# Segments as the smaller of two running sums, squares of the norm on ScalarE, and a new order of work

**Profiler page.** The page is one execution under the profiler, slowest core; times in us unless marked ns, Lnnn a source line. Parts: engine busy times, 40 slices in busy tenths (PEclk is TensorE's granted clock), DMA queues, the critical chain, the costliest instruction groups (busy, mean ns, idle before and its releaser), DMA issues.

```text
span 1539.0 us, 13720 instructions
## 1 busy us (share of the span) xinstructions
PE 1326.4 (86%) x4368; PEld 689.2 (45%) x4368; DVE 1072.2 (70%) x2665; ACT 379.4 (25%) x1007; POOL 660.8 (43%) x541
## 2 busy tenths in 40 slices
PE   8999989997778888888888988888888888789877
PEld 4556874443334444444444444444443434444433
DVE  3546898786777767677776776778677776767754
ACT  2114262121212222222222222222222222222221
POOL 0001135543455545445455444554544544554441
PEclk9999999999999999999999999999999999989998
DMA  7740069999999999999999999999999999999995
GB/s 254 195 166 1 28 255 408 408 421 417 419 421 415 422 421 409 421 413 411 421 421 406 412 421 408 422 415 412 399 422 421 418 422 401 423 416 414 408 421 225
DMA packets 88044, 570.80 MB, mean 371 GB/s; under 512 B 10115, under 2 KB 15524, under 8 KB 21540
## 3 DMA queue, kind: packets, MB, share of 16 engines
q0 software_dynamic: 73728, 536.90, 84.8%
q1 hardware_dynamic: 14244, 33.03, 6.4%
HBM read 566.23 MB, written 3.67 MB: 370 GB/s over the span
## 4 chain that ended last, share of the span: by engine, by line
DMA 51%; PE 33%; DVE 10%; ACT 3%; issue 2%; POOL 1%; SPq 0%; DVEq 0%; ACTq 0%; POOLq 0%
DMA arena<-in_experts_du_dram,arena 50%; PE ps L1374 21%; PE ps L1142 5%; DVE arena L965 5%; PE ps L1313 2%; ACT arena L571 1%; PE ps L1348 1%; DVE arena L977 1%; ACT arena L560 1%; POOL wide L389 1%; PE ps L1129 1%; PE ps L1165 0%; DVE arena L862 0%; PE ps L1157 0%; ACT arena L435 0%
## 5 line engine op out<-in xcount | busy, mean ns | idle before, releaser
L1374 PE MATMUL ps<-arena 128*128 128x512 f32 x1588 | 764.1, 629 | 119.7 <-ACT arena L571 119.5
L389 POOL DMA_INDIRECT arena<-in_experts_du_dram,arena x409 | 515.7, 1261 | 484.3 <-PE ps L1374 409.4
L1374 PEld LDWEIGHTS ps<-arena 128*128 128x128 f32 x1588 | 315.6, 203 | 535.5 <-issue 378.9
L965 DVE CUSTOM_DVE_ANT_0 arena<-arena,wide 128x1024 f32<-128x1024 f32 x204 | 246.8, 1224 | 120.9 <-DMA arena<-in_experts_du_dram,arena 120.0
L965 DVE CUSTOM_DVE_ANT_0 arena<-arena 128x1024 f32<-128x1024 f32 x205 | 248.1, 1225 | 112.4 <-DMA arena<-in_experts_du_dram,arena 111.4
L1374 PE MATMUL ps<-wide,arena 128*128 128x512 f32 x412 | 213.6, 644 | 71.3 <-ACT arena L571 71.0
L560 ACT ACTIVATE arena<-arena 128x4 f32<-128x4 f32 (+2 forms) x133 | 27.3, 205 | 929.6 <-DVE arena L965 929.6
L389 POOL DMA_INDIRECT wide<-in_experts_du_dram,arena x103 | 127.5, 1238 | 206.6 <-PE ps L1374 184.3
L571 ACT ACTIVATE arena<-ident,arena 128x128 f32<-128x128 f32 x500 | 160.6, 390 | 47.6 <-DVE arena L977 47.6
L1374 PEld LDWEIGHTS ps<-wide,arena 128*128 128x128 f32 x412 | 77.7, 199 | 172.7 <-ACT arena L571 94.4
L1142 PE MATMUL ps<-arena 128*128 128x512 f32 x192 | 83.2, 593 | 0.0
(11 more groups left out here) (181 smaller groups left out, 987.8 us busy)
## 6 DMA issues: line engine op xcount, KB each, us to landing
arena<-in_w_in_blocks_dram SPq DMA_DIRECT2D x16, 512.0 KB, 10.3
arena<-in_experts_du_dram,arena POOLq DMA_INDIRECT x409, 13.7
wide<-in_w_query_dram SPq DMA_DIRECT2D x5, 1024.0 KB, 9.8
wide<-in_w_out_dram SPq DMA_DIRECT2D x1, 4096.0 KB, 17.8
h<-in_x_dram SPq DMA_DIRECT2D x4, 512.0 KB, 9.2
arena<-in_w_query_dram SPq DMA_DIRECT2D x2, 1024.0 KB, 7.1
wide<-in_experts_du_dram,arena POOLq DMA_INDIRECT x103, 13.2
arena<-in_x_t_dram SPq DMA_DIRECT2D x3, 512.0 KB, 6.4
```

The lines of the kernel that those rows point to most:

```text
L389: gp.indirect_dma_start(rows[b], None, experts_du, bass.IndirectOffsetOnAxis(ap=idx[:, (q // PH) % 2, q % PH * TOPK + i:q % PH * TOPK + i ...
L965: v.tensor_tensor_reduce(down, down, xn2[s // SLOTS % 2], 1.0, 0.0, ALU.mult, ALU.add, pre[:, s % 16:s % 16 + 1]).then_inc(sem("dots"), 1)
L1374: last = mm(acc(t, b)[:], diag(s), up[:, b * 512:(b + 1) * 512], start=(s % SLOTS == 0), stop=False, skip_group_check=True)
```

**Timings so far.**

| | before |
|---|---|
| median of 3 runs | 1539.23 us (1537.77 to 1543.08) |
| profiled execution | 1540.8 us, span 1539.0 us, mean granted clock 0.953 |
| TensorE busy | 1326.4 us (86%) |
| VectorE busy | 1072.2 us (70%) |
| ScalarE busy | 379.4 us (25%) |
| GpSimd busy | 660.8 us (43%) |
| gathers (queue of software DMA) | 536.90 MB, 84.8% of 16 engines' span |

**Task.**

```python
def ssd_scan(x, dt, A, Bm, Cm):          # 4 chunks of 128 tokens, 8 heads in 2 groups
    X = (x.astype(f32) * dt[..., None]).reshape(b, c, L, g, r, p)
    a_cum = jnp.cumsum(a, axis=-1)
    seg = a_cum[..., :, None] - a_cum[..., None, :]
    Lmat = jnp.where(causal, jnp.exp(jnp.where(causal, seg, 0.0)), 0.0)
    CB = jnp.einsum('bclgn,bcsgn->bgcls', Cg, Bg)
    y_diag = jnp.einsum('bgrcls,bcsgrp->bclgrp', CB[:, :, None] * Lmat, X)
    ...

def hybrid_mixer(...):
    ...
    attn_out = sliding_window_attention(q, k, v, sinks, rel_bias)
    ...
    y = ssd_scan(xs, dt, A, Bm, Cm) + d_skip.astype(jnp.float32)[:, None] * xs.astype(jnp.float32)
    y = y.reshape(b, s, SSD_INNER) * jax.nn.silu(z.astype(jnp.float32))
    ssd_out = rms_norm(y, ssd_norm_w).astype(xn.dtype)
    return jnp.concatenate([attn_out, ssd_out], axis=-1) @ w_out

def peer(...):                            # 8 heads x top 16 of 128 x 128 experts, per token
    ...
    u = expert_down[ib]
    pre = jnp.einsum('bthkd,btd->bthk', u, xb).astype(f32)
    act = (jax.nn.gelu(pre, approximate=False) * gb).astype(xb.dtype)
    return jnp.einsum('bthk,bthkd->btd', act, expert_up[ib])

h = h + hybrid_mixer(rms_norm(h, norm_mix)); h = h + peer(rms_norm(h, norm_ffn)); return rms_norm(h, norm_final)
```

**Change tried.** Three things. `ssd_segments` on VectorE takes, for four heads in one operation, the smaller of the spread row and the column's running sum; the column's sum is subtracted afterwards, as the bias of the exponential on ScalarE, which therefore runs once per head (eight times per chunk, 128x128 each, in place of twice 128x512) and reads a negated copy of the sums made once. The sum of squares of the gated output is a ScalarE operation (`squared_y`) in place of one of VectorE in `ssd_norm`. And the order of the stages is another one on all four engines; two gathers got waits of their own (slots 7 and 8). The diff, with the tails of the three long order lists left out and eight columns of indentation taken off:

```diff
@@ -230,6 +230,7 @@
 a_pad = dtv[:, 0:4, :].rearrange("p i c -> p (i c)")
 acum_rows = a_pad
+acum_neg = sm[:, 0:4, :].rearrange("p i c -> p (i c)")
 def heads(z):
     return z.rearrange("p (h c) -> p h c", h=SH)
@@ -377,6 +378,10 @@
             gp.wait_ge(sem("score_sb"), 4 * NT)
         elif s == 6:
             gp.wait_ge(sem("pv_ps"), NT)
+        elif s == 7:
+            gp.wait_ge(sem("score_ps"), 2 * NT)
+        elif s == 8:
+            gp.wait_ge(sem("pv_ps"), NT)
         elif s == 9:
             gp.wait_ge(sem("mixS_ps"), NT)
             gp.wait_ge(sem("mixA_ps"), NT)
@@ -391,35 +396,35 @@
             ).then_inc(sem(f"row{b}"), 16)
     skip(0)
+    skip(1)
+    state_decay(1)
+    add_off(1)
     gate(0)
-    state_decay(1)
-    skip(1)
-    add_off(1)
+    gate(1)
     skip(2)
-    gate(1)
+    add_off(2)
     state_decay(2)
-    add_off(2)
+    gate(2)
     gather(0)
-    gate(2)
-    gather(1)
     skip(3)
     gather(2)
-    gather(5)
     add_off(3)
     gather(3)
+    gate(3)
     gather(7)
-    gate(3)
+    gather(1)
+    gather(5)
+    gather(4)
+    gather(8)
+    gather(6)
     gather(10)
-    gather(4)
-    gather(6)
-    gather(8)
     gather(9)
     gather(11)
     gather(12)
     gather(13)
     gather(14)
+    gather(16)
     gather(15)
-    gather(16)
     gather(17)
     gather(18)
     gather(19)
@@ -463,6 +468,7 @@
     def decay_exps():
         act.wait_ge(sem("acum_ps"), 1)
         copy(dec[:, 0, :], ps[B_ACUM][:, 0:32], "acum_sb")
+        copy(acum_neg, ps[B_ACUM][:, 0:32], "acum_neg", scale=-1.0)
         copy(dec[:, 1, :], ps[B_ACUM][:, 0:32], "decays", ACT.Exp)
         copy(dec[:, 2, :], ps[B_ACUM][:, 32:64], "decays", ACT.Exp)
         act.wait_ge(sem("acum_rows_ps"), 1)
@@ -493,8 +499,12 @@
     def ssd_decay(c):
         for g in range(SG):
-            act.wait_ge(sem("seg_sb"), SH * c + SR * (g + 1))
-            copy(decay[:, g], decay[:, g], "seg_exp", ACT.Exp)
+            act.wait_ge(sem("seg_sb"), SG * c + g + 1)
+            for r in range(SR):
+                hh = c * SH + SR * g + r
+                one_head = decay[:, g, r * P:(r + 1) * P]
+                nc.scalar.activation(one_head, one_head, ACT.Exp, bias=acum_neg[:, hh:hh + 1]
+                                     ).then_inc(sem("seg_exp"), 1)
     def softmax(c, part):
@@ -515,6 +525,13 @@
         else:
             late = ps[B_ATT[b % 2]][:].rearrange("p (i q) -> p i q", i=4)[:, 1::2, :]
             copy(probT[:, b, :].rearrange("p (i q) -> p i q", i=4)[:, 1::2, :], late, "pt_sb")
+
+    def squared_y(c):
+
+        act.wait_ge(sem("gated"), c + 1)
+        if c:
+            act.wait_ge(sem("mixS_ps"), c)
+        copy(mix_s, yb[:, c, :], "sq_y", ACT.Square, accum_out=sm[:, 5, 0:1])
     def mixed(c, part):
@@ -582,80 +599,84 @@
     decay_exps()
     ssd_start(0)
     ssd_decay(0)
+    ssd_decay(1)
+    ssd_start(1)
     softmax(0, 0)
     gates_z(0)
     softmax(0, 1)
     turned(0, 0)
     turned(0, 1)
+    squared_y(0)
     turned(0, 2)
     turned(0, 3)
-    ssd_start(1)
     mixed(0, 1)
     mixed(0, 0)
-    ssd_decay(1)
+    ssd_start(2)
+    squared_half(0)
     softmax(1, 0)
+    ssd_decay(2)
+    turned(1, 0)
+    gates_z(1)
     softmax(1, 1)
-    squared_half(0)
     squared_half(1)
-    turned(1, 0)
+    turned(1, 1)
+    squared_y(1)
+    turned(1, 2)
+    gates_z(2)
+    turned(1, 3)
     transposed(0, 0)
-    ssd_start(2)
+    ssd_decay(3)
     transposed(0, 1)
-    turned(1, 1)
-    gates_z(1)
-    turned(1, 2)
-    ssd_decay(2)
+    ssd_start(3)
     query(0)
     keyed(0)
-    turned(1, 3)
-    gates_z(2)
-    ssd_start(3)
     softmax(2, 0)
     softmax(2, 1)
+    squared_y(2)
+    mixed(1, 1)
     turned(2, 0)
     turned(2, 1)
-    mixed(1, 1)
+    turned(2, 2)
+    turned(2, 3)
+    mixed(1, 0)
+    gates_z(3)
     query(1)
-    turned(2, 2)
+    exp_gates(0)
     keyed(1)
-    turned(2, 3)
-    exp_gates(0)
-    group(0, 1)
...
@@ -802,15 +823,15 @@
         for g in range(SG):
             dve.wait_ge(sem("seg_ps"), SG * c + g + 1)
-            for r in range(SR):
-                v.tensor_scalar(decay[:, g, r * P:(r + 1) * P], ps[B_SEG[g]][:, r * P:(r + 1) * P],
-                                dec[:, 0, c * SH + SR * g + r:c * SH + SR * g + r + 1], 0.0, ALU.subtract, ALU.min
-                                ).then_inc(sem("seg_sb"), 1)
+            by_head = dec[:, 0, c * SH + SR * g:c * SH + SR * (g + 1)].unsqueeze(2).to_broadcast([P, SR, P])
+            v.tensor_tensor(decay[:, g].rearrange("p (r l) -> p r l", r=SR),
+                            ps[B_SEG[g]][:].rearrange("p (r l) -> p r l", r=SR), by_head, ALU.min
+                            ).then_inc(sem("seg_sb"), 1)
     def ssd_masks(c):
         for g in range(SG):
-            dve.wait_ge(sem("seg_exp"), SG * c + g + 1)
+            dve.wait_ge(sem("seg_exp"), SH * c + SR * (g + 1))
             dg = decay[:, g].rearrange("p (r l) -> p r l", r=SR)
             go(v.tensor_tensor(dg, dg, cbT[:, g * P:(g + 1) * P].unsqueeze(1).to_broadcast([P, SR, P]),
                                ALU.mult), "lm_ready")
@@ -840,10 +861,9 @@
     def ssd_norm(c):
-        dve.wait_ge(sem("gated"), c + 1)
+        dve.wait_ge(sem("sq_y"), c + 1)
         if c:
             dve.wait_ge(sem("mixS_ps"), c)
-        go(v.tensor_tensor_reduce(mix_s, yb[:, c, :], yb[:, c, :], 1.0, 0.0, ALU.mult, ALU.add, sm[:, 5, 0:1]))
         rms(sm[:, 5, 1:2], sm[:, 5, 0:1], rz[:, 1, c:c + 1], "dve_step")
         go(v.tensor_tensor(sm[:, 5, 1:2], sm[:, 5, 1:2], rz[:, 0, c:c + 1], ALU.mult))
         go(v.scalar_tensor_tensor(mix_s, yb[:, c, :], sm[:, 5, 1:2], wn[:], ALU.mult, ALU.mult), "mixS_ready")
@@ -992,104 +1012,104 @@
     projected(S_K, qkT[:, 0, :])
     time_steps()
     projected(S_Q, qkT[:, 1, :])
+    to_chunk_end()
     projected(S_Q + 1, qkT[:, 2, :])
+    ssd_inputs(0)
     projected(S_Q + 2, qkT[:, 3, :])
-    to_chunk_end()
+    ssd_segments(0)
+    ssd_state(0)
+    ssd_masks(0)
     projected(S_Q + 3, qkT[:, 4, :])
+    ssd_diagonal(0)
     scores(0, 0)
-    ssd_inputs(0)
-    ssd_segments(0)
+    ssd_segments(1)
     scores(0, 1)
+    ssd_inputs(1)
     maxima(0)
-    ssd_masks(0)
+    ssd_masks(1)
+    ssd_state(1)
     z_product(0)
-    ssd_diagonal(0)
-    ssd_state(0)
+    ssd_diagonal(1)
     ssd_norm(0)
     attended(0)
-    ssd_inputs(1)
-    ssd_segments(1)
-    ssd_masks(1)
+    ssd_segments(2)
     scores(1, 0)
+    ssd_inputs(2)
     scores(1, 1)
     maxima(1)
     add_projection(0, 0)
+    ssd_masks(2)
     add_projection(0, 1)
-    ssd_state(1)
-    ssd_diagonal(1)
-    norm_ffn_tile(0, early_w)
-    ssd_inputs(2)
-    go(v.tensor_copy(iota16, iota16i[:]))
-    ssd_segments(2)
-    ssd_masks(2)
     z_product(1)
     ssd_state(2)
+    norm_ffn_tile(0, early_w)
+    z_product(2)
+    ssd_diagonal(2)
+    ssd_segments(3)
+    attended(1)
+    go(v.tensor_copy(iota16, iota16i[:]))
+    ssd_norm(1)
+    scores(2, 0)
+    ssd_inputs(3)
+    ssd_masks(3)
+    scores(2, 1)
+    maxima(2)
     search_halves(0)
     search_sums(0)
     search_indices(0)
-    attended(1)
-    ssd_diagonal(2)
-    ssd_norm(1)
-    scores(2, 0)
-    z_product(2)
-    ssd_inputs(3)
-    scores(2, 1)
-    maxima(2)
-    ssd_segments(3)
+    ssd_norm(2)
+    attended(2)
+    z_product(3)
+    ssd_state(3)
+    scores(3, 0)
+    ssd_diagonal(3)
+    scores(3, 1)
+    maxima(3)
     dots(0, 1)
-    ssd_norm(2)
     search_halves(1)
-    attended(2)
+    ssd_norm(3)
+    search_sums(1)
     gates(0, 1)
     dots(1, 1)
-    scores(3, 0)
-    ssd_masks(3)
-    ssd_state(3)
-    scores(3, 1)
-    maxima(3)
-    ssd_diagonal(3)
-    z_product(3)
-    search_sums(1)
-    ssd_norm(3)
+    attended(3)
+    gates(1, 1)
     dots(2, 2)
-    gates(1, 1)
-    search_indices(1)
-    attended(3)
     gates(2, 2)
     dots(4, 4)
     gates(4, 4)
...
@@ -1191,7 +1211,7 @@
             pe.wait_ge(sem("decays"), 3)
             pe.wait_ge(sem("acum_rows"), 1)
         else:
-            pe.wait_ge(sem("seg_sb"), SH * c)
+            pe.wait_ge(sem("seg_sb"), SG * c)
             if c > 1:
                 pe.wait_ge(sem("off_read"), c - 1)
         for r in range(SR):
@@ -1214,7 +1234,7 @@
     def ssd_off(c):
         tc = slice(c * P, (c + 1) * P)
-        pe.wait_ge(sem("seg_sb"), SH * c + SR)
+        pe.wait_ge(sem("seg_sb"), SG * c + 1)
         pe.wait_ge(sem("state_ready"), c)
         for g in range(SG):
             last = mm(ps[B_OFF][:, g * 256:(g + 1) * 256], xconv[:, 6 + g, tc], state[:, g * 256:(g + 1) * 256],
@@ -1364,7 +1384,7 @@
         if s % SLOTS == 0:
             if t == 0:
                 pe.wait_ge(sem("off_read"), NT - 1)
-                pe.wait_ge(sem("seg_sb"), SH * NT)
+                pe.wait_ge(sem("seg_sb"), SG * NT)
             elif t == 1:
                 pe.wait_ge(sem("mixT_sb"), 2 * NT)
             else:
@@ -1412,108 +1432,108 @@
     project(S_K)
     project(S_Q)
     project(S_Q + 1)
+    decay_sums()
+    ssd_start(0)
```

(158 more changed lines are left out.)

**Effect.** New time over old: 1.0083, so slower.

The changed kernel took 1554.63 us, median of six executions (1538.93 to 1557.66 us), against 1539.58 us before (1536.87 to 1543.08 us): a ratio of 1.0083, 95% interval 1.0057 to 1.0109 (the two medians alone stand at 1.0098). It is slower, and the six do not lie round one value: one took 1538.93 us, the other five 1552.0 to 1557.7 us. The traced execution is the short one, so its profile shows what the change did to the early stages and not where the others lost their time.

A forecast was written before the change was run, and what follows sets the result against it. Expert gathers of about 1.05 MB bound the kernel, with DMA full from 231 us; of about 10.6 us unused DMA time before, net 4 us would be saved: 1539 - 4 = 1535 us, range 1529.5 to 1541.5.

The forecast's parts named there:

- the end follows the moment from which gathers flow without a gap: Whole kernel: DMA engines are full from 231 us to the last stretch; the change acts before that moment.
- The operations: Early chunks: less VectorE work, about 1.5 us per chunk and 6 us in all; ScalarE has slack for the additions.
- Segments: VectorE, per chunk: eight subtractions of 2.16 us become two wider operations of about 0.7 us each, some 0.7 us less.
- The square sum: Norm of the gated output: its 0.69 + 0.08 us leaves VectorE; ScalarE takes the squares.
- The early order: Stages before 231 us: a later first gather costs one or two gathers; chunk 3's recurrence ends about 4 us earlier.
- The first gather: Issued at 179.02 us before; some 15 us later behind moved stages, costing one or two gathers of 2.5 us.
- The bursts: Gathers starting at 212.56 and 224.04 us should start near 208 and 219 us, as chunk 3's recurrence ends earlier.
- The net gain of 4 us: Early stretch: about 4 us less unused DMA time after the late first gather is set against the earlier bursts.
- The other side: Early chunks: TensorE waits on the ScalarE chain, chunk 3 ends no earlier, 1543 us; slower by over 0.3% given 0.13.

**Why the prediction was wrong.**

The forecast was 1535 us and faster; the change made the kernel slower, 1554.63 against 1539.58 us by the medians, a ratio of 1.0083 (1.0057 to 1.0109).

The main cause is a wait of TensorE for the weights of the fifth query head. The new order put four matmuls of the output projection behind three more groups of experts, and SyncE asks for those weights only when they are done (it stood 23.7 us for them with its other condition met), so that the request went out at 293 us instead of 265 us; and it put the use of the weights at 307 us instead of 329 us. Of 63.6 us between request and use 14.0 were left, and beside full gathers the second half of these weights took 29 to 45 us to land. With the new order alone the traced execution has TensorE waiting 19.3 us for them, GpSimd sends no gather for 29.7 us, and the kernel took 1559.58 us. Two runs show the cause from both sides: the changed kernel with those four matmuls back in place took 1541.93 us, with none of ten executions over 1547 us; and the kernel before, with nothing changed but this request sent at 314 us, took 1551.74 us with a wait of 14.7 us in its trace. No execution of the changed kernel over 1550 us was traced; its wait is inferred from these runs.

- **Where the end is decided.** The forecast said that the end follows the moment from which gathers flow without a gap. The rule held: the loss is a gap of gathers. The step that failed is the next one, that the change acts only before 231 us. The new order reached to 330 us, where the DMA engines were full before, and made a new gap there. The forecast read the order lists for engines and gathers, and never asked which request of SyncE hangs on a stage that moved.
- **The operations.** Segments were put at 0.7 us less per chunk; they measured 1.29 for 2.16 us, 0.9 us less. The square sum left VectorE as said. Over the whole execution VectorE was busy 1065.0 us for 1072.2, 7.2 us less where 6 were foretold; with the new order alone it was 1071.1 us. By itself this brought nothing: the arithmetic in the old order took 1543.41 us, ratio 1.0019.
- **The early order.** The first gather was put about 15 us later; it came 21.7 us later, at 200.68 for 179.02 us. The bursts were forecast near 208 and 219 us, from 212.56 and 224.04 us, and came at 209.60 and 221.68 us. One trace does not fix these times: the kernel before with only the request for weights sent later, whose stages up to 231 us are unchanged, has them at 215.50 and 226.98 us, and the changed kernel with four projection matmuls moved back, all of them behind 231 us, at 207.26 and 219.34 us. So the bursts were forecast rightly within the spread. The net gain of 4 us that was drawn from them came out in size: with the wait taken out (request back at 264 us, use back at 330 us) the change took 1536.45 us, ratio 0.9977 (0.9962 to 0.9992), 3.6 us less than before. That it comes from the bursts is not shown, and the agreement may be luck. From 154 to 231 us the DMA engines moved 10.9 MB before and 10.7 MB in the changed kernel, 11.3 MB with the wait taken out, and 9.9 MB in the old early stages of the run with the later request: the spread between two traces of the same stages, some 1 MB, is one gather, and at 2.5 us each it is most of the gain.
- **The other side.** The forecast named stalls behind the longer way through ScalarE, at 1543 us. TensorE was busy 39.56 of 40 us in the stretch where they should have shown. The slower end came by a transfer that the forecast did not mention.

Why one execution of six was short, 1538.93 us: in its trace these weights landed in 9.1 and 11.2 us. GpSimd had sent no gather for 8.0 us until 298.81 us, since TensorE was in twelve projection matmuls (24 in the trace, where each stands twice), and the queue of gathers ran low. The packets of the two queues show the race. Gathers are q0, the weights q1 (packets, MB, share of the engines): first the kernel before from 275 to 305 us, then the changed kernel from 297 to 305 us, then the new order alone from 292 to 306 and from 306 to 326 us.

```profile
q0 software_dynamic: 1574, 11.46, 92.9%
q1 hardware_dynamic: 1572, 0.80, 9.4%
```

```profile
q0 software_dynamic: 255, 1.85, 57.4%
q1 hardware_dynamic: 2077, 1.05, 51.5%
```

```profile
q0 software_dynamic: 626, 4.59, 80.2%
q1 hardware_dynamic: 1735, 0.88, 23.8%
```

```profile
q0 software_dynamic: 1033, 7.43, 89.6%
q1 hardware_dynamic: 345, 0.17, 3.0%
```

Beside full gathers one packet of weights (0.5 KB) moved for each packet of gathers (7.3 KB), 1572 for 1574. In the short execution nearly all 2080 packets of the weights moved in the lull. With the new order alone 1735 had moved by 306 us, the next burst of gathers had begun at 298.40 us, and the last 345 took until 326 us. The Trainium skill, "DMA: Bandwidth & Descriptors", section "Queues, rings and completion order", says that each DMA engine takes turns among the queues that have work, a packet at a time. By that rule a transfer of many small packets moves on at the pace of the gathers' large ones as long as these keep coming; the traces agree, in the equal counts and in the landing times (24 to 45 us for a half beside gathers, 9 to 11 us in the lull).

What stays open is the changed kernel's own share of short and long executions. Of the six and of five more executions of it exactly two were short, 1538.93 and 1540.02 us, and these are the two that were traced; the nine others took 1552.0 to 1558.7 us. Whether being traced (or being the first of its series) makes the execution short, or whether it was chance, no run shows.

**What to carry to other kernels.**

When stages are put in another order, list for every transfer what releases its request and what uses it first, and take the time between the two from the trace before and after; compare it with the landing time beside full queues, not with the shortest one seen. Here four small matmuls, in themselves off every path, held back a request: with them alone put back the changed kernel's median fell by 12.7 us, and with the use of the weights put back too by 18.2 us. And where executions of one kernel fall into two groups, the trace at hand may be of the other group: an altered kernel whose traced execution is a long one shows what the first trace can't. Two traces of the same stages also differ, here by 3 us in when a burst begins, so that a shift of that size needs more than one trace on each side.

**What was not expected of the hardware.**

- The same transfer of 1 MB in two halves landed after 9.1 and 11.2 us in a lull of the gathers, and after 24.7 and 45.0 us (kernel before), 23.6 and 44.1 us (changed kernel, request early) and 24.8 and 29.1 us (kernel before, request late) beside them, though it is only 1.05 MB and the DMA engines moved some 18 MB in those 45 us. Beside full gathers it moved packet for packet with them, 1572 packets of 0.5 KB for 1574 of 7.3 KB in 30 us.
- After TensorE's waits of 19.3, 14.7 and 5.7 us the same 32 matmuls took 6.16, 5.86 and 5.80 us in place of 3.73. The granted clock of 308 to 350 us was 0.67, 0.84 and 0.94 in these three, 0.96 in the kernel before.
